# First projection of a decoder layer: high and low parts side by side as stationary operand for dt and the samples' z, and the first weight requests placed in the load of x

## The edit

The samples' part of z is formed by a new unit per chunk, `rows`: the 8 samples' high and low columns stand side by side as a stationary operand of 16 columns, and the high, then the low part of 256 weight columns moves, in 16 matmuls. It leaves high and low rows apart; `fold_rows`, eight small matmuls with a 0/1 matrix, adds and transposes them. For dt the 16 weight columns' high and low parts stand side by side as 32 stationary columns, x moves in two halves of 260 columns, 16 matmuls each, and `fold_dt` adds and transposes. The dt chunk moves from the end to sixth place. The fourth product, low times low, is now added for these columns. The requests for the first two weight chunks are made right behind those for x, in the stage before.

```diff
--- before.py
+++ after.py
@@ load_x @@
-def load_x(nc, m, t):
+def load_x(nc, m, t, weights):
...
             sp.dma_start(xr[0:TS, NC, :], t["x_sample"][:, 0, :]).then_inc(s_x, 16)
+            for c in range(2):
+                weights(sp, c)
@@ project @@
-def project(nc, m, t, name, first, last, units, pj):
+def project(nc, m, name, chunks, units, weights, s_w, pj):
...
+        x_pair = m.sb(ctx, "pa_x_pair", [128, KT, 2 * TS], R32)
+        w_pair = m.sb(ctx, "pa_w_pair", [128, KT, 2 * AH], R32)
+        fold = m.sb(ctx, "pa_fold", [32, AH + TS])
         def operands(i):
-            return tuple(a[:, i % 2, :, 0:chunks[i][1]] for a in (m.w_raw, m.w_hi, m.w_lo))
+            n = chunks[i][1]
+            if n == AH:
+                return m.w_raw[:, i % 2, :, 0:n], w_pair[:, :, 0:n], w_pair[:, :, n:2 * n]
+            return tuple(a[:, i % 2, :, 0:n] for a in (m.w_raw, m.w_hi, m.w_lo))
         @block.sync
         def _(sp):
-            for c, (c0, n) in enumerate(chunks):
-                if c >= 2:
-                    sp.wait_ge(s_lo, c - 1)
-                sp.dma_start(m.w_raw[:, c % 2, :, 0:n], ...).then_inc(s_w[c % 2], 16)
+            for c in range(2, len(chunks)):
+                sp.wait_ge(s_lo, c - 1)
+                weights(sp, c)
             for i in range(3):
                 pj.load(sp, i)
         @block.tensor
         def _(pe):
+            def left(j):
+                pe.wait_ge(s_ea if j % 2 else s_ev, j // 2 + 1)
+            for i, (form, c, off, n, a, b, _) in enumerate(units):
                 pe.wait_ge(s_lo, c + 1)
                 if i >= 8:
-                    pe.wait_ge(s_ea if i % 2 else s_ev, (i - 8) // 2 + 1)
...
+                    left(i - 8)
+                out = m.bank[:, i % 8]
+                if form == "fold_rows":
+                    pe.wait_ge(s_fold, 2)
+                    for j in n:
+                        left(j)
+                    for k in range(KT):
+                        ins = pe.matmul(out[:, k * TS:(k + 1) * TS], a[:, k * 128:(k + 1) * 128], fold[0:2 * TS, AH:AH + TS],
+                                        start=True, stop=True)
+                elif form == "fold_dt":
+                    pe.wait_ge(s_fold, 2)
+                    for j in n:
+                        left(j)
+                    for k in range(NC):
+                        pe.matmul(out[:, k * AH:(k + 1) * AH], a[:, k * 128:(k + 1) * 128], fold[:, 0:AH], start=True, stop=True)
+                    ins = pe.matmul(out[0:AH, NC * AH:NC * AH + TS], fold[:, 0:AH], a[:, TP:T], start=True, stop=True)
+                elif form == "rows":
+                    pe.wait_ge(s_fold, 4)
+                    for k in range(KT):
+                        for j, wp in enumerate((m.w_hi, m.w_lo)):
+                            ins = pe.matmul(out[0:2 * TS, 0:n], x_pair[:, k, :], wp[:, c % 2, k, off:off + n],
+                                            start=(k == 0 and j == 0), stop=(k == KT - 1 and j == 1))
+                elif form == "dt":
+                    for k in range(KT):
+                        for j, xp in enumerate((m.x_hi, m.x_lo)):
+                            ins = pe.matmul(out[0:2 * n, 0:b - a], w_pair[:, k, :], xp[:, k, a:b],
+                                            start=(k == 0 and j == 0), stop=(k == KT - 1 and j == 1))
+                else:
...
         @block.vector
...
+            dve.tensor_tensor(fold[:, 0:AH], m.ident[0:32, 0:AH], m.ident[0:32, AH:2 * AH], ALU.add).then_inc(s_fold, 1)
+            dve.tensor_tensor(fold[0:2 * TS, AH:AH + TS], m.ident[0:2 * TS, 0:TS], m.ident[0:2 * TS, TS:2 * TS], ALU.add).then_inc(s_fold, 1)
+            for i, part in enumerate((m.x_hi, m.x_lo)):
+                dve.tensor_copy(x_pair[:, :, i * TS:(i + 1) * TS], part[:, :, TP:T].bitcast(F32)).then_inc(s_fold, 1)
             evacuate(dve, dve.tensor_copy, 0, s_ev, split)
@@ mixer_a @@
-        units = []
-        for c in range(0, D, 256):
-            units += tok_units(Z0 + c, 256, lambda k, c=c: z[:, k, c:c + 256])
-            for j in range(2):
-                units.append(("chan", Z0 + c + 128 * j, 128, TP, T, [(zs[:, c // 128 + j, :], 128, 0, TS)]))
-        for i in range(AM):
-            units += chan_units(XBC0 + 128 * i, raw[:, i, 3:515], raws[:, i, :])
-        units += tok_units(DT0, AH, lambda k: dtr[:, k, :])
-        units.append(("chan", DT0, AH, TP, T, [(dts_raw, AH, 0, TS)]))
-        project(nc, m, t, "pa", Z0, BQ0, units, pj)
+        s_w = [pj.stage.sem(f"paw{i}") for i in range(2)]
+        with ExitStack() as weighing:
+            m.project_memory(weighing, "pa")
+            chunks = [(Z0 + 256 * i, 256) for i in range(4)] + [(XBC0, 256), (DT0, AH)] + [(XBC0 + 256 * i, 256) for i in range(1, 6)]
+
+            def weights(sp, c):
+                c0, n = chunks[c]
+                sp.dma_start(m.w_raw[:, c % 2, :, 0:n], t["w_in"][0, :, c0:c0 + n].rearrange("(k p) n -> p k n", p=128))\
+                    .then_inc(s_w[c % 2], 16)
+            load_x(nc, m, t, weights)
+            z_rows, dt_rows = m.sb(weighing, "pa_z_rows", [2 * TS, D]), m.sb(weighing, "pa_dt_rows", [2 * AH, T])
+            units, rows, halves = [], [], []
+            for i in range(4):
+                units += tok_units(i, 256, lambda k, c=256 * i: z[:, k, c:c + 256])
+                rows.append(len(units))
+                units.append(("rows", i, 0, 256, None, None, [(z_rows[:, 256 * i:256 * i + 256], 2 * TS, 0, 256)]))
+            for c in (4, 5, 6):
+                if c == 5:
+                    for a, b in ((0, HALF), (HALF, T)):
+                        halves.append(len(units))
+                        units.append(("dt", c, 0, AH, a, b, [(dt_rows[:, a:b], 2 * AH, 0, HALF)]))
+                else:
+                    i = 2 * (c - (c > 4) - 4)
+                    for j in range(2):
+                        units += chan_units(c, 128 * j, raw[:, i + j, 3:515], raws[:, i + j, :])
+                if c == 4:
+                    units.append(("fold_rows", c, 0, rows, z_rows, None, [...]))
+            units.append(("fold_dt", 6, 0, halves, dt_rows, None, [...]))
+            for c in range(7, 11):
...
+            project(nc, m, "pa", chunks, units, weights, s_w, pj)
@@ decoder_layer @@
             m.x_memory(front)
-            load_x(nc, m, t)
             m.projector_memory(front)
```

More of the change, by code:

```diff
@@ L216, in _ @@
                 act.copy(m.x_hi[:, ks, cols], src).then_inc(s_hi, 1)
-def project(nc, m, t, name, first, last, units, pj):
+def project(nc, m, name, chunks, units, weights, s_w, pj):
     with ExitStack() as ctx:
-        m.project_memory(ctx, name)
         st = Stage(nc, ctx, name)
[L229 to L232, removed]
+        s_u, s_ev, s_ea, s_hi, s_lo, s_fold = (st.sem(n) for n in ("u", "ev", "ea", "hi", "lo", "fold"))
+        chunk_of = [u[1] for u in units]
         last_unit = [max(i for i, c in enumerate(chunk_of) if c == k) for k in range(len(chunks))]
+        x_pair = m.sb(ctx, "pa_x_pair", [128, KT, 2 * TS], R32)
+        w_pair = m.sb(ctx, "pa_w_pair", [128, KT, 2 * AH], R32)
+        fold = m.sb(ctx, "pa_fold", [32, AH + TS])
         def operands(i):
-            return tuple(a[:, i % 2, :, 0:chunks[i][1]] for a in (m.w_raw, m.w_hi, m.w_lo))
+            n = chunks[i][1]
+            if n == AH:
+                return m.w_raw[:, i % 2, :, 0:n], w_pair[:, :, 0:n], w_pair[:, :, n:2 * n]
+            return tuple(a[:, i % 2, :, 0:n] for a in (m.w_raw, m.w_hi, m.w_lo))
         block = ctx.enter_context(nc.Block())
@@ L242, in _ @@
         def _(sp):
-            for c, (c0, n) in enumerate(chunks):
-                if c >= 2:
-                    sp.wait_ge(s_lo, c - 1)
-                sp.dma_start(m.w_raw[:, c % 2, :, 0:n], t["w_in"][0, :, c0:c0 + n].rearrange("(k p) n -> p k n", p=128))\
-                    .then_inc(s_w[c % 2], 16)
+            for c in range(2, len(chunks)):
+                sp.wait_ge(s_lo, c - 1)
+                weights(sp, c)
             for i in range(3):
@@ L252, in _ @@
         def _(pe):
-            for i, (form, c0, n, a, b, _) in enumerate(units):
-                c = chunk_of[i]
-                off = c0 - chunks[c][0]
+            def left(j):
+                pe.wait_ge(s_ea if j % 2 else s_ev, j // 2 + 1)
+            for i, (form, c, off, n, a, b, _) in enumerate(units):
                 pe.wait_ge(s_lo, c + 1)
                 if i >= 8:
-                    pe.wait_ge(s_ea if i % 2 else s_ev, (i - 8) // 2 + 1)
[L259 to L266, removed]
+                    left(i - 8)
[26 more added lines that the diff above has]
+                else:
+                    for k in range(KT):
+                        for j, (wp, xp) in enumerate(((m.w_hi, m.x_hi), (m.w_hi, m.x_lo), (m.w_lo, m.x_hi))):
+                            w, x = wp[:, c % 2, k, off:off + n], xp[:, k, a:b]
+                            flags = dict(start=(k == 0 and j == 0), stop=(k == KT - 1 and j == 2))
```

(30 more changed lines are left out.)

## What the kernel has to compute

```python
# 512 prompt tokens and 8 sample tokens (one each), D_MODEL = 1024
u = x @ prm['w_in']
(z, xbc, dt_raw, bq, bf, bi, bg, cq, ck, cv, gates) = jnp.split(u, np.cumsum(IN_WIDTHS)[:-1].tolist(), axis=-1)
ya, conv_new, ssm_new = _mamba2(z, xbc, dt_raw, ...)   # z: 1024 columns, xbc: 1536, dt_raw: 16
...                                                    # two more mixers, a merge, a mixture of experts
```

## Baseline

| | |
|---|---|
| device time, median of 3 | 2726.24 us (2718.66 to 2733.15) |
| profiled execution | span 2717.1 us; its time outside the profiler was not kept |
| mean granted TensorE clock | 0.905 |
| PE, DVE, ACT busy | 86%, 66%, 50% |
| first weight chunk requested | 19.78 us |
| first matmul of mixer A's stage | 198.73 us |

### Profiler output for the unedited kernel

How to read it: one execution, slowest core, us unless ns; L and a number is a source line. 1 busy time by engine, 2 the same in 40 slices (tenths; PEclk the granted TensorE clock), 3 DMA queues, 4 the chain that set the end, 5 groups by cost and what they waited for, 6 DMA issues and landing times. The chain is left out here.

```text
span 2717.1 us, 35503 instructions
## 1 busy us (share of the span) xinstructions
PE 2327.7 (86%) x13371; PEld 2018.9 (74%) x13371; DVE 1794.0 (66%) x1721; ACT 1359.0 (50%) x1292; POOL 306.6 (11%) x214
## 2 busy tenths in 40 slices
PE   6998888688679896578835999999999999999985
PEld 6997877688667796578634778777777787787771
DVE  2217454758663354435455888888888898998875
ACT  1115454263251362133304777777777777777751
POOL 0000112016000000100221011111111111111110
PEclk8889989899887897789956999999999999999996
DMA  3213225661434634173235899999999999999955
GB/s 112 63 43 108 63 80 156 206 208 56 129 110 126 200 95 151 45 249 117 78 110 196 342 379 367 368 367 367 375 372 372 368 372 369 379 373 380 366 228 212
DMA packets 292458, 615.25 MB, mean 226 GB/s; under 512 B 25972, under 2 KB 186144, under 8 KB 258764
## 3 DMA queue, kind: packets, MB, share of 16 engines
q1 hardware_dynamic: 259036, 554.68, 56.9%
q0 software_dynamic: 12112, 34.30, 3.3%
q10 hardware_dynamic: 21216, 24.95, 2.6%
HBM read 549.86 MB, written 66.64 MB: 227 GB/s over the span
## 5 line engine op out<-in xcount | busy, mean ns | idle before, releaser
L2531 DVE TENSOR_TENSOR ew_lo<-ew_raw,ew_hi 128x2048 fp32r<-128x2048 f32 x384 | 875.1, 2290 | 143.7 <-ACT ew_hi L2580 142.4
L2580 ACT CAST ew_hi<-ew_raw 128x2048 fp32r<-128x2048 f32 x384 | 733.0, 1916 | 290.7 <-PE bank L2483 224.4
L369 PE MATMUL bank<-x_hi,p_hi 128*128 128x256 f32 (+1 forms) x1184 | 370.7, 313 | 86.8 <-DVE p_lo L347 61.9
L369 PE MATMUL bank<-x_lo,p_hi 128*128 128x256 f32 (+1 forms) x1184 | 356.6, 301 | 0.0
L369 PE MATMUL bank<-x_hi,p_lo 128*128 128x256 f32 (+1 forms) x1184 | 355.0, 300 | 0.0
L369 PEld LDWEIGHTS bank<-x_hi,p_hi 128*128 128x128 f32 x1184 | 247.9, 209 | 107.7 <-issue 74.9
L2483 PE MATMUL bank<-ew_hi,ex_hi 128*128 128x512 f32 x1024 | 279.6, 395 | 0.4 <-DVE ex_lo L2536 0.4
L2483 PE MATMUL bank<-ew_hi,ex_lo 128*128 128x512 f32 x1024 | 275.5, 391 | 0.0
L2483 PE MATMUL bank<-ew_lo,ex_hi 128*128 128x512 f32 x1024 | 275.1, 391 | 0.0
L369 PEld LDWEIGHTS bank<-x_lo,p_hi 128*128 128x128 f32 x1184 | 247.7, 209 | 2.1 <-issue 2.1
L369 PEld LDWEIGHTS bank<-x_hi,p_lo 128*128 128x128 f32 x1184 | 246.0, 208 | 0.0
(11 more groups left out here) (487 smaller groups left out, 3870.3 us busy)
## 6 DMA issues: line engine op xcount, KB each, us to landing
ew_raw<-in_moe_w SPq DMA_DIRECT2D x384, 1024.0 KB, 6.6
p_raw<-in_w_in SPq DMA_DIRECT2D x74, 512.0 KB, 4.1
columns<-p_out ACTq DMA_DIRECT2D x74, 260.0 KB, 2.2
pa_w_raw<-in_w_in SPq DMA_DIRECT2D x10, 1024.0 KB
combine_arena<-choice_out SPq DMA_DIRECT2D x4, 2048.0 KB, 19.3
mg_gate<-columns SPq DMA_DIRECT2D x24, 260.0 KB, 4.3
cs_kv<-in_cache_kv_w SPq DMA_DIRECT2D x3, 2048.0 KB, 9.9
rows<-p_rows ACTq DMA_DIRECT2D x20, 256.0 KB
```

The lines of the kernel that those rows point to most:

```text
L369: last = pe.matmul(out[:, 0:b - a], w[:, i % 3, k, :], x[:, k, a:b], start=(k == 0 and j == 0), stop=(k == KT - 1 and j == 2))
L2531: dve.tensor_tensor(m.w_lo[:, p % RING, :], m.raw[:, p % RAW, :], m.w_hi[:, p % RING, :].bitcast(F32), ALU.subtract).then_inc(s_lo, 1)
L2580: act.copy(m.w_hi[:, p % RING, :], m.raw[:, p % RAW, :]).then_inc(s_hi, 1)
```

## Forecast, written ahead of the run

TensorE was taken to bound the projection. Gains of 24 us (z), 9 (dt) and 5 (start) make 38, with 2 or 3 more from mixer A's stage: 2726 - 41 = 2685 us, range 2668 to 2702.

## Measured

Change in run time: -1.4%.

| | before | after |
|---|---|---|
| device time, median | 2724.09 us (2718.66 to 2733.15, 4 runs) | 2686.04 us (2684.11 to 2688.22, 4 runs) |
| ratio, 95% interval | | 0.9861 [0.9835, 0.9887] |
| profiled execution: its time, span | 2718.66, 2717.1 us | 2688.22, 2686.6 us |
| projection, first to last matmul | 29.28 to 193.75 us | 24.24 to 156.19 us |
| first matmul of mixer A's stage | 198.73 us | 162.18 us |

The median is 38 us lower. The time given for the profiled execution of before is the one of its four that fits the span (in every other run here the time lies 1.6 to 2.7 us above it). It was the fastest of before and that of after was its slowest, so the spans differ by 30.5 us only.

The account below looks back on a forecast made before the run.

Parts of the forecast that it names:

- A narrow matmul costs as much as a wide one: Projection: matmuls with 8 moving columns start 0.11 us apart, with 256 columns 0.12, so the number of matmuls counts.
- Most falls go with the narrow matmuls: z stretch, mean clock 0.84: most falls of TensorE's clock were expected to disappear with the narrow matmuls.
- the way to no gain: Clock falls move into the 16- and 32-column stationary matmuls and the mixers; four hundredths less clock give 45 us back, 2730 us.
- The z term, 24 us: Projection's z stretch: 80.3 us becomes 56 through fewer matmuls and a higher clock, a gain of 24 us.
- dt, 9 us: Projection's dt stretch: 15.9 us becomes 4 us of matmuls, plus 1.5 for two folds and 1.5 of stall; gain 9.
- Start, 5.4 us: Start of the projection: with the first weights already there, the split starts near 19.6 us, 5.4 us earlier.
- The feared delay of x by the weights: Start, weaker case: the 2 MB of weights delay the rows of x by some 7 us, losing the start; 2697 us.
- 2 to 3 us more from mixer A's stage: Mixer A's stage, behind the projection: 2 or 3 us more gain because it now starts behind wide matmuls.
- All later work moves with it: Stages behind the projection: all wait for it, so the gain moves to the end, 2726 - 41 = 2685 us.

## Afterwards

### Why the prediction was right

The forecast was 2685 us, by a gain of 41 us; measured were 2686.04 us and a gain of 38.05 us between the medians (ratio 0.9861, 0.9835 to 0.9887). The time fits better than the gain, since a fourth run lowered the median of before from 2726.24 to 2724.09 us. The parts that the gain was built on, z, dt and the start, held within 1 us each; the last part, 2 to 3 us from mixer A's stage, came by luck, as shown below.

**Main cause.** The projection (the first product, columns z, xbc and dt) is what all later stages wait for. It took 132.0 us from first to last matmul instead of 164.5, and began 5.0 us earlier, because wide matmuls replaced three times as many narrow ones, which also had made TensorE's clock fall. Of these 37.6 us about 17 are matmuls saved, about 15 are the clock, and 5 the earlier start. How the first two are split:

- **Matmuls saved.** For z, 192 matmuls with 8 moving columns went and 64 with 256 came. At full clock the first start 0.111 us apart and the second 0.117, so 21.3 - 7.5 = 13.8 us. For dt, 96 narrow ones and a small unit (11.3 us at full clock) became 32 wide ones with a gap behind them, 4.5 us, and two folds (one of them belongs to z), 3.2 us: 3.6 us.
- **Clock.** z and xbc together gained 24.1 us, so 10.3 are left for the clock. The windows of the profile bear it out within about 1 us: the z part of 77.2 us had a mean clock of 0.85 before, a loss of 11.6 us, and its 55.3 us had 0.95 after, a loss of 2.8. The fall that ran on into xbc, 6.0 us at 0.56, was a loss of 2.6 more, and xbc had none after. For dt 15.9 us at 0.67 against 11.3 at full clock is 4.6 us.
- **The clock's part tested.** Widening the narrow matmuls of the kernel before to 256 columns, with their number unchanged, shortened the same stretch from 164.5 to 153.9 us and took every fall out of it but the low level at the start. More columns cost less time. Putting the narrow z matmuls alone back into the changed kernel brought the falls back and lengthened the stretch from 132.0 to 155.0 us.

**A narrow matmul costs as much as a wide one: held.** The prediction counted matmuls and not columns. The reason can be read from the stationary side, in the kernel before: matmuls with 128 stationary and 8 moving columns start 0.111 us apart at full clock and 0.213 at the low one (the first two lines), and those with 16 stationary and 8 moving columns 0.026 us apart, also at the low clock (the last two).

```profile
106.05 0.35 PE L264 MATMUL bank<-x_lo,pa_w_hi 128*128 128x8 f32 x1
106.26 0.35 PE L264 MATMUL bank<-x_hi,pa_w_lo 128*128 128x8 f32 x1
...
193.73 0.17 PE L264 MATMUL bank<-x_lo,pa_w_hi 128*16 128x8 f32 x1
193.75 0.17 PE L264 MATMUL bank<-x_hi,pa_w_lo 128*16 128x8 f32 x1
```

The Trainium skill, page "TensorE: Matmul & The Clock Gate", section "LDWEIGHTS (loading the stationary operand)", gives the load of a stationary operand as its columns divided by 1.2, in ns: 107 for 128 columns. The spacing in the trace is near it for 128 at full clock (111), but not at the low clock (213), and for 16 columns the formula gives 13 where the starts are 26 apart; here the measurement decides. The change puts the few rows on the stationary side, so that each matmul, at 0.117 us, carries 256 moving columns.

**Most falls go with the narrow matmuls: held.** The granted clock was 1.00 from 30 us to the end of the projection at 156 us. The 16- and 32-column stationary operands with 256 or 260 moving columns did not bring a fall, so the way to no gain that the prediction named did not come about. Nor did the falls move into the mixers at a price: mixer A's stage became 5.5 us shorter (328.5 to 323.0) and the stages from there to the experts 1.0 us longer.

**The z term, 24 us: right as a difference, with a wrong label.** The prediction expected 24 us less for a stretch of 80.3 us, the window from 29.30 to 109.60 us of the kernel before, which it called the z stretch. z ended at 106.5 us; the last 3 us were xbc's, at the low clock. Since the same window was carried into the sum after the change, the difference was not harmed: z gained 21.9 us and xbc 2.2, together 24.1.

**dt, 9 us: measured 8.2.** The prediction had 4 us of matmuls, 1.5 for the two folds and 1.5 for a stall in front of the next chunk. The folds take 3.2 us, twice the forecast, and the stall 0.8 us, half of it, so dt fell short by 0.8 us. With dt put back alone, the projection was 10.6 us longer; the fold of z (2.0 us), which is taken off in the 8.2, stays in both kernels there, and the first ten microseconds, at a mean clock of 0.71 instead of 0.75, lost 0.4 us more.

**Start, 5.4 us: measured 5.0.** The prediction had the weights there when the stage begins. With the requests put back alone the first matmul came at 29.1 us instead of 24.2. Over the six traces it came at 23.8 to 25.1 us in the three kernels with the early requests and at 28.1 to 29.3 us in the three without, 4.4 us apart on average. The feared delay of x by the weights behind it was about 1 us, not 7: the transposes of x began at 11.3, 11.6 and 12.0 us with the early requests and at 10.4, 10.8 and 11.1 us without. In the pair of before and after it cost nothing, as 32 transposes took 5.64 us instead of 6.13; but that varies from trace to trace, 5.29 to 6.33 us, with and without the early requests.

**2 to 3 us more from mixer A's stage: luck.** The prediction gave as the reason that the stage now starts behind wide matmuls. The pause between the projection's last matmul and mixer A's first grew by 1.0 us (4.98 to 5.99): ScalarE begins to convert the next projection's weights 0.65 us behind the last matmul's start and not 0.35 ahead of it, as it first copies out full units where it had small ones before. Behind this pause the stage began at the low clock all the same (0.52 from 162 to 166 us). Mixer A's stage was 5.5 us shorter, but the other traces speak against the reason: behind the widened matmuls of the kernel before it took 328.3 us, as long as before, and behind the narrow matmuls of dt put back alone 324.7, nearly as short as in the changed kernel. With only the requests put back, and the same matmuls ahead of it as in the changed kernel, it took 326.8. So this stage varies by some us for causes that these runs do not show, and that the lead at the start of the experts was 41.0 us, the size forecast for the whole, is in part luck; the lead that belongs to the change is the 36.5 us at mixer A's first matmul.

**All later work moves with it: held within some us.** The stages between mixer A and the experts took 909 to 917 us in the six traces. The experts' stage lasted from 1203.5 to 1224.6 us in the six traces, with the same instructions in each: 1206.8 before, 1216.8 after, 1219.5 with the narrow matmuls of before widened, and 1203.5, 1210.8 and 1224.6 with z's matmuls, dt and the requests put back. The rate at which data came moved against it, 358 GB/s in the shortest and 352 in the longest. This spread has no clear order by how early the stage starts (the longest began at 1402 us, the shortest at 1425). It is large enough for the medians of the whole kernel to differ by 38 us and not 41, and for the kernel with z's matmuls put back to lie 16 us above the changed one, where it was 27 behind at the start of the experts; that it is the reason is not shown. That the changed kernel's experts are slower by a few microseconds for a reason of their own is not excluded by these runs.

### What to carry to other kernels

Count matmuls, not columns, where the moving side is narrow: turn the product so that the few rows are stationary, put the high and low parts side by side there, and pay a fold for it (here 3.2 us for two). Look at the granted clock in short windows behind every stretch of narrow matmuls, even when TensorE is shown busy throughout; here the clock was worth nearly as much as the work saved. For a change of some microseconds compare a landmark ahead of the noisy stages (the first matmul of the next stage) and not only the time of the whole, and do not credit a stage behind it with a gain before a control shows that the stage does not vary by as much.

### What the runs showed of the hardware

- TensorE's clock fell to 1.2 GHz while the profile shows no idle time of the engine: 4.00 us busy out of 4.00 at 0.50, during and behind stretches of 48 matmuls of 8 moving columns, each some 5 us long. The same stretches with 256 moving columns kept 2.4 GHz (4.00 of 4.00 us at 1.00). The Trainium skill, page "TensorE: Matmul & The Clock Gate", section "HAM oscillation — how this bites in real kernels", lays the oscillation of the clock to idle gaps. The falls inside this projection had no gap before them; here the measurement decides.
- How long the clock stays low behind a start varies from trace to trace: the first ten microseconds of the projection had a mean between 0.69 and 0.80 in the six traces. That alone moves the end by up to 1.1 us.
- Where requests for 2 MB of weights stood right behind those for the rows of x, on the same queue, the work on these rows began 0.9 us later on average (three traces with them, three without).
